# First attention's scores from stacked fp32r parts instead of fp32 operands

### Which function is being tuned?

```python
proj = h @ w_in
q, k, v, g_a, z, xbc, dt_raw = jnp.split(proj, EVEN_SPLITS, axis=-1)
q = q.reshape(b, s, DA_HEADS, 2, DA_HEAD_DIM)      # 8 heads, 2 maps, 64
k = k.reshape(b, s, DA_HEADS, 2, DA_HEAD_DIM)
v = v.reshape(b, s, DA_HEADS, 2 * DA_HEAD_DIM)
...
logits = jnp.einsum('bqhmd,bshmd->bhmqs', qi, k).astype(jnp.float32) * scale
logits = logits - slopes[None, :, None, None, None] * dist.astype(jnp.float32)[None, None, None]
logits = jnp.where((dist >= 0)[None, None, None], logits, -jnp.inf)
p = jax.nn.softmax(logits, axis=-1)
attn = p[:, :, 0] - lam * p[:, :, 1]
return jnp.einsum('bhqs,bshe->bqhe', attn.astype(v.dtype), v)
```

### Which lines change?

ScalarE rounds each head's `qT` and `kT` to fp32r (`high`), and GpSimd subtracts to get the low parts (`low`). Twelve SBUF-to-SBUF transfers of 64x512 (128 KB) per head, issued on the SyncE queue between weight units, put together per map a query stack (high part in rows 0 to 63, low part in rows 64 to 127) and two key stacks (the high part twice, the low part twice). A map's scores are then two fp32r matmuls over 128 rows into the same bank: together they hold all four products of high and low parts. Heads 0 and 1 are prepared beside the first projection, heads 2 to 7 within the attention, in free tiles of the arena. A few semaphores are dropped or joined, and branches of `attend` that no caller takes are removed.

```diff
+                for p in parts:
+                    p.before_unit(sp, u)
                 if u >= RAW:
                     sp.wait_ge(lo_ready, u - RAW + 1)
                 sp.dma_start(raw[:, u % RAW, :], w_dram[u]).then_inc(raw_loaded[u % RAW], 16)
...
                 def pool(self, pool):
-                    if lead:
-                        lead.pool(pool, fill)
-                    elif fill:
-                        fill.pool(pool)
+                    for f in range(1, fill.n + 1):
+                        cut_low(pool, fill.u0 + f)
+                        if stacks and f in stacks.LOW_AFTER:
+                            stacks.low(pool, stacks.LOW_AFTER[f])
...
                             if i >= NS:
                                 pe.wait_ge(expd if u["mask"] is None else maxed, i - NS + 1)
+                            pe.wait_ge(*u["ready"])
                             for m in range(maps):
-                                last = pe.matmul(score(i, m), u["q"][m], u["k"][m], start=True, stop=True)
+                                for which in range(2):
+                                    last = pe.matmul(score(i, m), u["q"][m], u["k"][m][which], start=which == 0,
+                                                     stop=which == 1)
                             last.then_inc(scored, 1)
...
                             last.then_inc(expd, 1)
+                        if stacks and step % 4 == 0 and 2 <= step // 4 + 1 < DA_H:
+                            stacks.high(act, step // 4 + 1)
...
+            PLACES = ((46, 47, 48, 49, 50, 51), (24, 25, 26, 27, 28, 29), (30, 31, 44, 45, 0, 8),
+                      (46, 47, 48, 49, 50, 51), (24, 25, 26, 27, 28, 29), (1, 9, 2, 10, 3, 11),
+                      (30, 31, 0, 8, 4, 12), (24, 25, 26, 27, 28, 29))
+            SPREAD_BEFORE = {22: 0, 27: 1, 39: 2, 41: 3, 42: 4, 44: 5, 45: 6, 47: 7}
+            LOW_AFTER = {2: 2, 4: 3, 5: 4, 7: 5, 8: 6, 10: 7}
...
+            def high(self, act, h):
+                if h:
+                    act.wait_ge(stacked, 192 * h)
+                for whole, to in zip((qT, kT), self.rounded(h)):
+                    act.activation(tiles_r[:, to, :], whole[:, h, :], ACT.Copy).then_inc(st_hi, 1)
+
+            def low(self, pool, h):
+                pool.wait_ge(st_hi, 2 * h + 2)
+                for whole, at_lo, hi in zip((qT, kT), (h, 8 + h), self.rounded(h)):
+                    pool.tensor_tensor(tiles_r[:, at_lo, :], whole[:, h, :], tiles_r[:, hi, :].bitcast(F32), ALU.subtract)\
+                        .then_inc(st_lo, 1)
+
+            def before_unit(self, sp, u):
+                if u not in self.SPREAD_BEFORE:
+                    return
+                h = self.SPREAD_BEFORE[u]
+                q_hi, k_hi = self.rounded(h)
+                sp.wait_ge(st_lo, 2 * h + 2)
+                for m, r in enumerate((LOW, HIGH)):
+                    for to, part, src in ((self.query(h, m), LOW, q_hi), (self.query(h, m), HIGH, h),
+                                          (self.keys(h, m, 0), LOW, k_hi), (self.keys(h, m, 0), HIGH, k_hi),
+                                          (self.keys(h, m, 1), LOW, 8 + h), (self.keys(h, m, 1), HIGH, 8 + h)):
+                        sp.dma_start(to[part, :].bitcast(F32), tiles_r[r, src, :].bitcast(F32)).then_inc(stacked, 16)
```

More of the change, by code:

```diff
@@ L191, in build, with stream @@
         cut_before = [0]
-        def stream(sp, n_cut):
+        def stream(sp, n_cut, parts):
             end = min(cut_before[0] + n_cut + RAW, N_UNITS)
             for u in range(issued[0], end):
+                for p in parts:
+                    p.before_unit(sp, u)
                 if u >= RAW:
@@ L245, in _ @@
                         p.sync(sp)
-                    stream(sp, n_cut)
+                    stream(sp, n_cut, parts)
                     for p in parts:
@@ L288, in store @@
                 pass
+            def before_unit(self, sp, u):
+                pass
             def pe(self, pe):
@@ L309, in build @@
         x_tile = [sem(f"x_tile{t}") for t in range(NT)]
-        setup_chain, lam_dots, lam_exps, sub_ready = (
-            sem(m) for m in ("setup_chain", "lam_dots", "lam_exps", "sub_ready"))
+        setup_chain, lam_exps = (sem(m) for m in ("setup_chain", "lam_exps"))
         class Setup(Part):
@@ L337, in act @@
             def act(self, act):
-                act.wait_ge(lam_dots, 2)
+                act.wait_ge(setup_chain, 5)
                 act.activation(small[:, 334:336], small[:, 332:334], ACT.Exp).then_inc(lam_exps, 1)
@@ L347, in dve @@
                 dve.wait_ge(setup_chain, 3)
[L348 to L351, removed]
+                dve.tensor_reduce(small[:, 332:333], scr[:, 0:64], AXX, ALU.add).then_inc(setup_chain, 1)
+                dve.tensor_reduce(small[:, 333:334], scr[:, 64:128], AXX, ALU.add).then_inc(setup_chain, 1)
+                dve.tensor_scalar(subln8, col("subln"), 0.5 * (1.0 - LAMBDA_INIT), None, ALU.mult)
+                dve.tensor_scalar(neg_sink, row("sinks"), -1.0, None, ALU.mult)
                 dve.wait_ge(lam_exps, 2)
-                dve.tensor_scalar(neg_a, small[:, 336:352], -1.0, None, ALU.mult).then_inc(sub_ready, 1)
+                dve.tensor_scalar(neg_a, small[:, 336:352], -1.0, None, ALU.mult)
                 dve.tensor_tensor(small[:, 352:353], small[:, 334:335], small[:, 335:336], ALU.subtract)\
                    .then_inc(setup_chain, 1)
-                dve.wait_ge(setup_chain, 4)
-                dve.tensor_scalar(neg_lam, small[:, 352:353], LAMBDA_INIT, -1.0, ALU.add, ALU.mult)\
-                   .then_inc(sub_ready, 1)
+                dve.wait_ge(setup_chain, 6)
+                dve.tensor_scalar(neg_lam, small[:, 352:353], LAMBDA_INIT, -1.0, ALU.add, ALU.mult)
                 dve.wait_ge(tables_loaded, 16)
@@ L736, in pe, with attend @@
                 pe.wait_ge(*self.attention.outputs)
-        def attend(tag, units, maps=1, fill=None, squares=None, lead=None):
+        def attend(tag, units, maps=1, fill=None, squares=None, lead=None, stacks=None):
             n = len(units)
@@ L768, in turn_bank @@
                 return t_bank + i % nb_t
-            names = ["scored", "maxed", "expd", "mixed", "turned", "pT_out", "valued", "out", "chain",
-                     "esink", "squared"]
-            scored, maxed, expd, mixed, turned, pT_out, valued, out_done, dve_chain, esunk, squared = (
+            names = ["scored", "maxed", "expd", "mixed", "turned", "pT_out", "valued", "out", "chain", "squared"]
+            scored, maxed, expd, mixed, turned, pT_out, valued, out_done, dve_chain, squared = (
                 sem(tag + "_" + m) for m in names)
@@ L847, in act @@
                             act.wait_ge(maxed, i + 1)
-                            if "sink" in u:
-                                act.activation(stat(ESINK, i), u["sink"], ACT.Exp, bias=stat(NMAX, i))\
-                                   .then_inc(esunk, 1)
                             for m in range(maps):
@@ L896, in dve @@
                                 dve.wait_ge(expd, i + 1)
-                                if "sink" in u:
-                                    dve.wait_ge(esunk, i + 1)
-                                    link(dve.tensor_tensor(stat(DEN, i), stat(DEN, i), stat(ESINK, i), ALU.add))
                                 link(dve.reciprocal(stat(RDEN, i), stat(DEN, i)))
@@ L1179, in build, with query, keys, rounded @@
         norm_a = Norm("norm_a", x, NT, EPS_A, "norm_a", part(G, [NT, D]), lambda t: (x_tile[t], 16), first=0, tables=True)
-        first_projection = Projection("in_a", "in_a", jobs, outs, norm=norm_a)
+        tiles_r = at("tiles_r", [P, 52, S], F32R, ARENA)
+        st_hi, st_lo, stacked = (sem(m) for m in ("st_hi", "st_lo", "stacked"))
+        LOW, HIGH = slice(0, 64), slice(64, 128)
+        class HeadStacks(Part):
+            PLACES = ((46, 47, 48, 49, 50, 51), (24, 25, 26, 27, 28, 29), (30, 31, 44, 45, 0, 8),
[3 more added lines that the diff above has]
+            LOW_AFTER = {2: 2, 4: 3, 5: 4, 7: 5, 8: 6, 10: 7}
+            def query(self, h, m):
+                return tiles_r[:, self.PLACES[h][m], :]
+            def keys(self, h, m, which):
+                return tiles_r[:, self.PLACES[h][2 + 2 * which + m], :]
+            def rounded(self, h):
+                return ((42, 43), (44, 45))[h] if h < 2 else (h - 1, 7 + h)
+            def high(self, act, h):
[8 more added lines that the diff above has]
+                        .then_inc(st_lo, 1)
+            def before_unit(self, sp, u):
+                if u not in self.SPREAD_BEFORE:
[8 more added lines that the diff above has]
+                        sp.dma_start(to[part, :].bitcast(F32), tiles_r[r, src, :].bitcast(F32)).then_inc(stacked, 16)
+            def later_act(self, act, f):
+                if f in (18, 22):
+                    if f == 18:
+                        act.wait_ge(first_projection.out_act, 8)
```

(19 more changed lines are left out.)

### What does the profiler show before the change?

How to read it: one execution, slowest core, us unless ns; L and a number is a source line. 1 busy time by engine, 2 the same in 40 slices (tenths; PEclk the granted TensorE clock), 3 DMA queues, 4 the chain that set the end, 5 groups by cost and what they waited for, 6 DMA issues and landing times. The chain is left out here.

```text
span 1611.5 us, 20633 instructions
## 1 busy us (share of the span) xinstructions
PE 1545.6 (96%) x7850; PEld 1264.9 (78%) x7850; DVE 809.7 (50%) x1618; ACT 659.4 (41%) x1369; POOL 231.1 (14%) x146
## 2 busy tenths in 40 slices
PE   7999999999899999998999999999989999999997
PEld 6888777777787889877878777778767888888886
DVE  3323288857733566536634476747556333333224
ACT  4222355565523367624235544563245222222122
POOL 0000022155300012200012233222102000000000
PEclk9999999999999999999999999989999999999999
DMA  5232211111322431023521221112220323232322
GB/s 211 92 105 92 92 54 51 53 53 40 118 92 79 139 90 48 33 92 106 158 79 54 103 66 54 52 53 93 91 79 27 105 93 103 92 105 92 96 100 78
DMA packets 39777, 137.60 MB, mean 85 GB/s; under 512 B 4928, under 2 KB 5312, under 8 KB 39552
## 3 DMA queue, kind: packets, MB, share of 16 engines
q1 hardware_dynamic: 33984, 123.75, 23.4%
q10 hardware_dynamic: 5696, 12.55, 2.5%
HBM read 128.02 MB, written 2.10 MB: 81 GB/s over the span
## 5 line engine op out<-in xcount | busy, mean ns | idle before, releaser
L213 ACT ACTIVATE cut_hi<-raw 128x1024 fp32r<-128x1024 f32 x228 | 241.8, 1060 | 602.3 <-PE ps L230 593.3
L230 PE MATMUL ps<-h_hi,cut_hi 128*128 128x512 f32 (+1 forms) x1120 | 449.3, 401 | 9.8 <-DVE arena L1233 6.1
L218 DVE TENSOR_TENSOR cut_lo<-raw,cut_hi 128x1024 fp32r<-128x1024 f32 x172 | 211.4, 1229 | 461.3 <-ACT cut_hi L213 459.5
L232 PE MATMUL ps<-h_hi,cut_lo 128*128 128x512 f32 (+1 forms) x1120 | 435.8, 389 | 0.0
L231 PE MATMUL ps<-h_lo,cut_hi 128*128 128x512 f32 (+1 forms) x1120 | 435.3, 389 | 0.0
L230 PEld LDWEIGHTS ps<-h_hi,cut_hi 128*128 128x128 f32 x1120 | 210.9, 188 | 74.0 <-issue 21.9
L232 PEld LDWEIGHTS ps<-h_hi,cut_lo 128*128 128x128 f32 x1120 | 210.7, 188 | 44.8
L231 PEld LDWEIGHTS ps<-h_lo,cut_hi 128*128 128x128 f32 x1120 | 211.2, 189 | 37.5
L218 POOL TENSOR_TENSOR cut_lo<-raw,cut_hi 128x1024 fp32r<-128x1024 f32 x56 | 134.7, 2406 | 644.9 <-ACT cut_hi L213 644.9
L230 PE MATMUL ps<-cut_hi,h_hi 128*128 128x512 f32 (+1 forms) x304 | 118.2, 389 | 5.9 <-DVE cut_lo L218 5.8
L231 PE MATMUL ps<-cut_lo,h_hi 128*128 128x512 f32 (+1 forms) x304 | 117.4, 386 | 0.0
(11 more groups left out here) (348 smaller groups left out, 2193.8 us busy)
## 6 DMA issues: line engine op xcount, KB each, us to landing
raw<-weights SPq DMA_DIRECT2D x228, 512.0 KB, 3.3
scr<-scr ACTq DMA_DIRECT2D x34, 64.0 KB, 3.5
x<-x_in SPq DMA_DIRECT2D x4, 512.0 KB, 6.2
x<-x_in ACTq DMA_DIRECT2D x1, 2048.0 KB, 8.5
q_stack<-qT_lo ACTq DMA_DIRECT2D x16, 128.0 KB, 2.3
out<-x SPq DMA_DIRECT2D x4, 512.0 KB, 2.6
consts<-tables ACTq DMA_DIRECT2D x1, 1732.0 KB, 7.9
big_row<-big_in ACTq DMA_DIRECT2D x2, 512.0 KB, 7.0
```

The costliest lines, as they stand in the source:

```text
L213: act.activation(cut_hi[:, u % CUT, :], raw[:, u % RAW, :], ACT.Copy).then_inc(hi_ready, 1)
L218: eng.tensor_tensor(cut_lo[:, u % CUT, :], raw[:, u % RAW, :], cut_hi[:, u % CUT, :].bitcast(F32), ALU.subtract).then_inc(lo_ready, 1)
L230: a = pe.matmul(out, left[0], right[0], start=start, stop=False)
L232: return a, pe.matmul(out, left[1], right[0], start=False, stop=stop)
```

### What were the times without the change?

| what | value |
|---|---|
| time, median of 3 runs | 1614.55 us (1613.93 to 1615.47) |
| span of the profiled execution | 1611.5 us |
| TensorE / VectorE / ScalarE / GpSimd busy, whole span | 96% / 50% / 41% / 14% |
| first attention's score records | 128, from 197.5 to 315.4 us |
| 197 to 228 us: TensorE, VectorE, ScalarE, GpSimd busy | 30.14, 23.99, 16.18, 7.16 us of 31 |
| 228 to 257 us | 29.00, 24.60, 15.63, 7.13 us of 29 |
| 257 to 286 us | 29.00, 24.51, 16.12, 7.11 us of 29 |
| 286 to 315 us | 29.00, 24.86, 16.77, 7.12 us of 29 |
| granted TensorE clock in these stretches | 1.00 |
| DMA share of 16 engines in these stretches | 0.16 to 0.18 |

### What was expected?

The prediction took TensorE to bound the first attention. Cheaper scores save 0.45 us a head, 3.5 us in all, with copies and subtractions in slack and transfers just fitting: 1611.2 us, range 1608.5 to 1617.5 us.

### What happened to the run time?

The kernel became 0.3% slower: 1619.80 us (median of 20 runs, 1617.19 to 1628.21) against 1615.37 us before (20 runs). The profiled execution took 1615.4 us against a span of 1611.5 us.

A forecast was written before the change was run, and what follows sets the result against it.

The forecast's parts named there:

- TensorE bounds the stage: First attention, 228 to 315 us: TensorE is busy in every microsecond, so what the scores save should shorten the stage.
- the scores get cheaper by overhead, not by columns: First attention's scores: columns cost the same, less overhead saves 0.15 to 0.2 us per wider row tile, 3.5 us in all.
- the copies and subtractions lie in slack: First attention: ScalarE's copies (1.2 us a head) and GpSimd's subtractions (about 2.4 us) cost no time.
- twelve transfers take 7.3 us and just fit: Each head's stacks: 5.1 us for 1.57 MB plus landing, about 7.3 us, perhaps half a microsecond of waiting in the tightest head.
- the low parts are ready 7 to 10 us before the scores: First attention: by the trace, a head's low parts can be ready 7 to 10 us before its first score.
- The strongest way to a slower end: First attention's scores: transfers take 10 us, six heads come about 1.6 us late each, 1620.5 us; slower had chance 0.22.
- the likelier case: First attention: the transfers just fit before the scores and the kernel takes 1611.2 us; faster had chance 0.46.

### Why was the prediction wrong?

The change puts each head's queries and keys together into stacks by twelve transfers of 128 KB within SBUF, issued one after another on the SyncE queue. The main cause of the slower end: a head's stacks are about 9.4 us in coming, from the first issue to the first score, and TensorE is there after 7.6 to 8.6 us, so it waits at the first score of each of six heads, 8.9 us in all, where the cheaper scores give back 5 us. With the transfers left out and the scores taken from an older stack, the kernel took 1609.6 us against 1614.9 us for the kernel before; with them it took 1619.8 us against 1615.4 us. The stage adds up: 5.0 us saved, 8.9 us of waits and by estimate 1.6 us at half clock behind one of them (last section) make 5.5 us, and 4.9 us were measured.

- **That TensorE bounds the stage, and that the scores get cheaper by overhead, not by columns: right, with the saving put too low, at 3.5 us.** The stage became 5.0 us shorter without the waits. The way out of the 64-row matmuls was sized well: the 384-column scores and the next two starts went from 1.18 to 1.02 us, and the 128-column scores, which were to save nothing there, took 0.76 us before and after. Left out was the way in: six value records ahead of the scores take 0.59 us instead of 0.76, and ahead of the other scores it is about 0.1 to 0.2 us less too. Added up over the starts around the scores, both are by estimate some 9 us, of which 5.0 came through. TensorE's waits for VectorE and ScalarE after the first score rose from 1.6 to 3.5 us in the run without the transfers; the rest is not accounted for.
- **That the copies and subtractions lie in slack: right beside the old scores, not wholly beside the new ones.** With seven heads prepared beside unchanged fp32 scores the kernel took 1615.2 us against 1614.8 us. In the changed kernel three of GpSimd's subtractions run together with a pass of VectorE that then takes 1.7 us instead of 0.75, and TensorE waits for it, 1.0 us in all.
- **That twelve transfers take 7.3 us and just fit: wrong, and this is the step that failed.** They took 9.4 us. The term was 5.1 us for 1.57 MB at 311 GB/s, with 2.3 us for the landing of the last transfer. The rate was read from the totals of another queue, which also loads from HBM. The transfers over 64 rows moved 203 and 209 GB/s with the DMA engines 86 to 89% busy, which makes 7.7 us before the last one lands. Issuing was not priced at all: one queue issued a transfer every 0.6 us, so twelve need 7.5 us. The two limits stand side by side. Eight issues with the same bytes brought the stacks only 0.5 us earlier in head 2 (9.1 us, at 205 GB/s, 1617.3 us for the kernel); twice the issues with the same bytes cost 54 us (1673.5 us, engines 43% busy). Only fewer issues and fewer bytes together took waits away: with six transfers instead of twelve in three heads, their waits were gone and the kernel took 1614.9 us, that of before. Both prices could have been read from the old trace, where the stacks of the sliding attention are put together by transfers of the same size over 64 rows: 207 GB/s with the engines 89% busy, and two issues on the ScalarE queue in 1.27 us (a stretch of 1 us with the share of the DMA engines and the GB/s last; then start us, us, queue, line, operation).

```profile
539.00:540.00 1.00, 1.00 (x7) 0.81 (x6) 1.00 (x2) 0.00 (x0) 0.00 (x0) 1.00 0.89 207
```

```profile
540.32 1.27 ACTq L1810 DMA_DIRECT2D k_los<-k_once_lo  x2
```

- **That the low parts are ready 7 to 10 us before the scores: about right, at its lower end.** It was read from the old trace, and 7.6 to 8.6 us were left. With the new scores and no waits TensorE goes through a head in 14.9 us, where it took 15.4 us.
- **The strongest way to a slower end was named and came about:** transfers of 10 us, six heads 1.6 us late each, 1620.5 us. Measured were 9.4 us, 1.5 us and 1619.8 us. That the end comes so close is partly luck: the saving in it was 1.5 us too small, and the stretch at half clock was not in it. It was given too small a chance, since the rate behind the likelier case was not taken from transfers of this shape.

The Trainium skill, page "SBUF — State Buffer", section "Door 1: The DMA port swizzle", says that a transfer over partitions 0 to 63 reaches only half of the 16 ports, and gives 196 GB/s measured at 1 MiB. The trace agrees in the rate: 203 and 209 GB/s for the 64-row transfers here, against 360 GB/s while a weight unit over 128 rows moved. That the ports are the reason is not shown, since no run moved the stacks over 128 rows, and the weight units also come from HBM and in rows of 4 KB instead of 2. The length of the rows does not look like the reason: with rows of 1 KB the engines moved 108 GB/s at a share of 0.43, which is no less for their busy time than 205 GB/s at 0.88.

### What carries over to other kernels?

A transfer that prepares an operand inside a busy stage has a deadline, and the sum must hold the issues (0.6 us each on one queue here), the bytes at the rate of a transfer of the same shape (205 GB/s for 64 rows of 2 KB within SBUF), and the landing of the last one (2.3 us). The slack is to be counted after the change, since the faster engine comes sooner. Where issues and bytes ask for about the same time, lowering one alone can do nearly nothing, as it did here for the issues. No run lowered the bytes alone, began a head's preparation earlier or shared the transfers between two queues.

### What did the runs show of the hardware that was not expected?

A wait of under 2 us can cost nearly its own length again. After the 1.77 us wait of head 7 in the changed kernel TensorE ran for 3.5 us at half its clock, 1.2 GHz, so that projection matmuls started every 0.43 us instead of 0.23. Busy time by stretch of the changed kernel (us; busy and count of TensorE's matmuls and weight loads, VectorE, ScalarE, GpSimd; granted clock; DMA share; GB/s):

```profile
305.00:307.40 2.40, 0.62 (x6) 0.49 (x5) 1.96 (x8) 1.58 (x5) 0.00 (x0) 1.00 0.90 220
307.40:310.90 3.50, 3.50 (x11) 2.73 (x11) 1.56 (x7) 1.38 (x7) 0.00 (x0) 0.51 0.19 77
```

Before it fell, TensorE had been busy for 0.62 of 2.40 us. Eight starts at 0.43 instead of 0.23 us are about 1.6 us, nearly a second wait. The waits of heads 2 and 3, 1.93 and 1.81 us long, had no such stretch behind them, and in the run where three heads took six transfers instead of twelve it was head 5 that had it, after 1.79 us (0.56 granted over the 3.9 us that follow). Why one wait has it and another of the same length has not stays open.
